# Loading the first key weights in the stage of the output projection, with one buffer for raw weights, and a three-place ring of modulation rows in the merge

## The chip, the cores and the metric

The program runs on the 8 cores of one Trainium2 chip, one copy of the same program on each. Cores 0 to 4 own the latent tokens (some 52 each), cores 5 to 7 the context tokens (some 43 each). No core waits for another. The metric is the device time of the slowest core in microseconds. Engines are PE (matrix products), PEld (its weight loads), ACT (ScalarE), DVE (VectorE), POOL (GpSimd) and SP, whose queue issues most of the DMAs.

## The reference, cut to what matters

Two trunk layers. Each has a mixer half and an expert half; the change lies at the border between the two. `norm2` and `peer_wq` belong to the second half:

```python
x = x + g1 * merge_out(mg, merge_heads(oa), ob, merge_heads(oc), wbr_l, wout_l)   # ends in y @ wout_l
h2 = rms_norm(x, norm2_l) * (1 + sc2) + sh2
x = x + g2 * peer(h2, pwq_l, psk_l, pu_l, pv_l)
# in peer, for each token:
q = (xt @ wq).reshape(t, PEER_HEADS, 2, PEER_DKEY // 2)
s1 = jnp.einsum('thd,nd->thn', q[:, :, 0], subkeys[0])
s2 = jnp.einsum('thd,nd->thn', q[:, :, 1], subkeys[1])
# top 16 of s1, of s2, and of their sums; softmax; gather experts; gelu; weighted sum
```

## The kernel before

All is float32. A product of matrices is made of three passes, high by high, low by high and high by low, so each weight is first split: ACT copies a raw unit into `w_high` (`high_unit`, L244, or L1807 in `key_scores`), and DVE or POOL subtracts it from the raw one into `w_low` (`low_unit`, L254, or L1796). A **unit** is 128 partitions x 2048 floats, 1 MB. Raw units lie in `w_raw`, which has RAW = 4 places; unit n goes to place n % 4 and its landing raises `landed[n % 4]`.

A layer runs as a row of stages. Each is an `nc.Block()`: every engine gets its own list of instructions, and all engines meet at a barrier when it ends. After each block SP clears the semaphores of the stage. In the order of the program, around the change:

- `merge`: 18 units of gate and branch weights, then the loads of the 4 units of `w_out` (`out_load`). In layer 0 it also loads 18 blocks of rows of `w_mod` through a ring `next_rows`, one for each unit (`load_modulation`, on SP), and DVE adds each into a sum (`add_modulation`). A load into the ring waits until the row that was there has been used, semaphore `used`.
- `out_project`: the products with `w_out` (`out_acc`), the last two units of it split here, then the gated sum into `x`. SP has no body in this stage.
- `norm` with `which` = 1: the norm in front of the experts. SP issues the load of the gain and then those of key units 0 to 3. ACT squares, takes the root, splits key unit 0 (high), modulates odd tiles, copies `h_hi`. POOL makes the low part of unit 0. DVE scales by the norm, modulates even tiles, makes `h_lo`. PE transposes. In layer 0 PE also sums columns into `ps_cols` (L305), and DVE copies the result (L521).
- `key_scores` (layer 0, two tiles of tokens) or `own_key_scores` (layer 1, one tile): SP issues the load of the subkeys and of units 4 to 7; PE makes the queries (`ps_q`), transposes the subkeys (`ps_sk`), and scores.

The work of an engine is in the order of the code; there is no scheduler. In layer 0 the loads of the keys go through `key_load`, which takes four DMAs of 256 KB for a unit, with rows of 1 KB; in layer 1 through `own_key_load`, one DMA of 1 MB, with rows of 2 KB. The order of the code in `merge` that matters for the ring is, on SP,

```python
sp.wait_ge(split, n - RAW + 1)
...                                   # load of unit n
for step in beside_units.get(n - RAW + 2, ()):
    load_modulation(sp, a, rows, steps, step, next_in, next_used)
```

and on DVE, for each unit, `low_unit` first and `add_modulation` last.

Of the kernel before, what the change touches and what calls it, by code (L numbers as in the profile page):

```python
# [21 lines left out]
F32R = mybir.dt.float32r  # L22
# [5 lines left out]
P = 128  # L28
D = 1024
KD = D // P  # L30
# [4 lines left out]
H = 4  # L35
DH = 128
# [18 lines left out]
NB = 3  # L55
BW = 512
# [3 lines left out]
NK = 128  # L60
# [6 lines left out]
RAW = 4  # L67
# [100 lines left out]
def sbuf(nc, name, shape, dt=F32):  # L168

    return nc.sbuf_tensor(f"{name}_{nc.next_id()}", shape, dt)  # L170
# [151 lines left out]


MERGE_STEPS = modulation_steps([(1, 0), (1, 1)])
MERGE_RING = 4


KEY_STEPS = modulation_steps([(1, 2), (0, 5), (1, 5)])
# [68 lines left out]
def norm(nc, b, a, l, which, load, landed, landings, tiles, scratch=None, rows=None, rows_in=()):  # L397
# [8 lines left out]
    NQ = len(tiles)  # L406

    rows_of = tiles[:SLOT_TILES] if pick else tiles
    with ExitStack() as ctx:
# [14 lines left out]
        if first:  # L424
            sums = [b.late_sums[:, i, :] for i in range(2)]
        with stage(nc, "squared", "dve_done", "rooted", "scaled", "turned", "h_done", "hi_done", "lo_done",
# [4 lines left out]
            @block.sync  # L431
            def _(sp):
                g = a["norm2" if which else "norm1"][l]
                if mix:
                    sp.dma_start(gain[:, :].rearrange("k (i r) -> k i r", i=4),
                                 g.rearrange("(i k r) -> k i r", i=4, k=KD)).then_inc(gain_in, 16)
                else:
                    sp.dma_start(gain[:, :], g.rearrange("(k p) -> k p", p=P)).then_inc(gain_in, 16)
                if first:
                    for n in range(FIRST_RING, len(FIRST_STEPS)):  # L440
                        load_modulation(sp, a, rows, FIRST_STEPS, n, rows_in, used)
                for n in range(RAW):
                    load(b, a, l, landed, sp, n)

            @block.gpsimd
            def _(pool):
# [127 lines left out]
def rotated_columns(l):  # L574
    return sum(n for jobs in rotary_turns(l) for _, _, n in jobs)
# [949 lines left out]
                        sum_everywhere(pe, b, pg[:, :], b.late_sums[:, 0, c * 512:c * 512 + 512]).then_inc(piece, 1)  # L1525


def out_project(nc, b, a, l, landed):

    qtiles = queries_of(l)  # L1530
    NQ = len(qtiles)
    with ExitStack() as ctx:
# [7 lines left out]
        with stage(nc, "high", "split", "multiplied", "gated", "added", "turned", "hi_done", "lo_done", "tile_done",  # L1540
                   also=landed) as (
                high, split, multiplied, gated, added, turned, hi_done, lo_done, tile_done), nc.Block() as block:
            @block.scalar
            def _(act):
                for n, g in enumerate(second_half):
                    high_group(act, tp, hhi, g, NQ, turned, hi_done, n)
                for n in range(OUT_AHEAD, OUT_UNITS):
                    high_unit(act, b, landed, multiplied, high, n, OUT_FIRST, landings=0)
# [1155 lines left out]
def program(nc, a):  # L2704
    RETIRED.clear()
    with ExitStack() as ctx:
# [19 lines left out]
        @contextmanager  # L2726
        def raw_units():
            with sbuf(nc, "w_raw", [P, RAW, UNIT], F32) as b.wraw:
                yield

        @contextmanager
        def split_units(high, low):
            b.spl, b.low_spl = high, low
            with sbuf(nc, "w_high", [P, high, UNIT], F32R) as b.whi, sbuf(nc, "w_low", [P, low, UNIT], F32R) as b.wlo:
                yield

        for l in range(DEPTH):
# [1 line left out]
            NQ = len(qtiles)  # L2739
            tiles = sorted({0, 1, *qtiles})  # L2740
            with sbuf(nc, "h_hi", [P, KD, len(tiles) * P], F32R) as b.hhi, \
                    sbuf(nc, "h_lo", [P, KD, len(tiles) * P], F32R) as b.hlo:
                with sbuf(nc, "y", [P, max(NQ * NB * BW, rotated_columns(l))]) as b.turn_scratch, \
                        sbuf(nc, "log_gamma", [P, 8]) as b.lg, sbuf(nc, "log_gamma_pairs", [P, 2, H // 2]) as b.lgp:

                    b.y = b.turn_scratch[:, 0:NQ * NB * BW].rearrange("p (t b n) -> p t b n", t=NQ, b=NB)
                    with raw_units(), ExitStack() as late:
                        if l == 0:
                            b.late_sums = late.enter_context(sbuf(nc, "late_sums", [P, 3, D]))
                        with early(nc) as merge_landed, early(nc) as out_landed:  # L2750
                            with sbuf(nc, "proj", [P, len(tiles), MIX_W]) as b.proj, \
                                    sbuf(nc, "cache_k", [P, 2, H, DH]) as b.kc, \
                                    sbuf(nc, "cache_v", [P, 2, H, DH]) as b.vc, early(nc, 2) as caches_in:

                                scratch = b.proj[:, :, :].rearrange("p t n -> p (t n)")
# [18 lines left out]
                with ExitStack() as late:  # L2774
                    b.slots = late.enter_context(sbuf(nc, "slots_t", [P, 5, NQ * P]))
                    with sbuf(nc, "best_keys", [P, NQ, 2 * PH, TOPK]) as b.best, \
                            sbuf(nc, "key_index", [P, NQ, 2 * PH, TOPK], U32) as b.index:
                        with raw_units():
                            if l:
                                with gather_buffers(nc, b), early(nc, GATHER_RING) as rows_u, \  # L2780
                                        early(nc, GATHER_RING) as rows_v:
                                    with split_units(3, 3), early(nc) as landed:
                                        norm(nc, b, a, l, 1, own_key_load, landed, 1, qtiles)
                                        own_key_scores(nc, b, a, l, landed, rows_u, rows_v)
                                    gather_experts(nc, b, a, l, rows_u, rows_v)
                                continue
                            with split_units(3, 3), early(nc) as landed:
                                norm(nc, b, a, l, 1, key_load, landed, 4, qtiles)
                                key_scores(nc, b, a, l, landed)
                    with early(nc, 4) as gates_out, \  # L2790
                            sbuf(nc, "gates_tile_0", [P, NK, P]) as b.gm0, \
                            sbuf(nc, "gates_tile_1_later", [P, 3 * NK // 4, P]) as b.gm1, \
                            early(nc, ROW_RING) as u_in, \
                            early(nc, ROW_RING) as v_in, early(nc, GATE_RING) as g_in:

                        def first_loads(sp):
                            for e in range(ROW_RING):
                                load_u(b, a, l, sp, e, u_in)
                                load_v(b, a, l, sp, e, v_in)
                            for e in range(GATE_RING):  # L2800
                                load_gates(b, sp, e, g_in, 1)

                        spread_gates(nc, b, gates_out, first_loads)
                        experts(nc, b, a, l, gates_out, u_in, v_in, g_in)
        final(nc, b, a)
        while RETIRED:
            RETIRED.pop().close()
# [36 lines left out]
```

## Time and profile before

| what | value |
|---|---|
| time, median of 3 runs | 1999.58 us (1994.27 to 2001.47) |
| time of the profiled execution | 1994.48 us |
| its span, slowest core (core 2) | 1992.9 us |
| spans of the other cores | 1966.0 to 1989.7 us |
| PE busy, core 2 | 1709.6 us (86%) |
| DVE, ACT, POOL busy | 1367.0, 795.6, 339.2 us |
| mean granted clock of PE, core 2 | 0.900 |

The median tells what a change is measured against. The profile is of one execution, and all times of single instructions are from it, in microseconds from the start of the span. Layer 0 runs to about 1430 us, most of it experts; layer 1 has one tile of tokens in the second half and takes the rest.

### The profile page before, as it was taken

What the parts mean: (1) busy time and instruction counts of PE and PEld (TensorE: products, weight loads), DVE (VectorE), ACT (ScalarE), POOL (GpSimd) and SP (SyncE); (2) the same over time, 40 slices, a digit from 0 to 9 for tenths busy, and PEclk for the clock granted to TensorE, in tenths of its full rate; (3) what the DMA queues carried; (4) which work ended last, traced back from release to release, by engine and by line L of the source; (5) the groups of instructions that cost most, each with busy time, mean ns of one, the idle gap of its engine ahead of it and who ended that gap; (6) DMA issues with size and microseconds to landing.
All of it is one profiled execution on the core that took longest, in us unless ns stands there. A gap on an engine that the chain in (4) does not pass through costs nothing. (4 is left out here: it accounts for less than half of the span.)

```text
span 1992.9 us, 24864 instructions; the slowest of 8 cores (1966.0 to 1992.9 us)
## 1 busy us (share of the span) xinstructions
PE 1709.6 (86%) x8893; PEld 1383.6 (69%) x8893; DVE 1367.0 (69%) x2319; ACT 795.6 (40%) x1203; POOL 339.2 (17%) x298
## 2 busy tenths in 40 slices
PE   2789668997898779999999999999989768656997
PEld 2667557877746669999999999999868656443332
DVE  5465765663997867787787778787556457696444
ACT  2223534333206744544554455445344356421001
POOL 0350020002417500000000000000023110035552
PEclk7789967997988989999999999999989869787999
DMA  9884354647450799999989898998177149517995
GB/s 276 210 226 126 92 181 150 245 154 138 109 180 1 220 270 256 258 232 243 229 223 233 223 222 221 233 217 222 39 219 225 49 129 288 176 55 248 321 325 217
DMA packets 264411, 392.74 MB, mean 197 GB/s; under 512 B 23937, under 2 KB 173729, under 8 KB 264161
## 3 DMA queue, kind: packets, MB, share of 16 engines
q1 hardware_dynamic: 215249, 319.27, 58.6%
q0 software_dynamic: 16400, 56.16, 8.7%
q10 hardware_dynamic: 32640, 15.74, 4.1%
q8 instruction: 71, 1.16, 0.3%
q14 instruction: 51, 0.42, 0.1%
HBM read 371.43 MB, written 21.71 MB: 197 GB/s over the span
## 5 line engine op out<-in xcount | busy, mean ns | idle before, releaser
L230 PE MATMUL ps_act<-h_hi,u_hi 128*128 128x256 f32 x1024 | 292.1, 285 | 18.7 <-DVE u_lo L2501 18.7
L231 PE MATMUL ps_act<-h_lo,u_hi 128*128 128x256 f32 x1024 | 292.3, 285 | 0.0
L232 PE MATMUL ps_act<-h_hi,u_lo 128*128 128x256 f32 x1024 | 292.1, 285 | 0.0
L244 ACT ACTIVATE w_high<-w_raw 128x2048 fp32r<-128x2048 f32 x93 | 177.9, 1915 | 270.2 <-PE proj_acc L232 127.5
L254 DVE TENSOR_TENSOR w_low<-w_raw,w_high 128x2048 fp32r<-128x2048 f32 x86 | 203.7, 2374 | 88.3 <-ACT w_high L244 49.9
L254 POOL TENSOR_TENSOR w_low<-w_raw,w_high 128x2048 fp32r<-128x2048 f32 x7 | 33.7, 4808 | 1149.1 <-ACT w_high L244 1149.1
L230 PEld LDWEIGHTS ps_act<-h_hi,u_hi 128*128 128x128 f32 x1024 | 198.5, 194 | 23.9 <-DVE u_lo L2501 19.0
L2520 DVE TENSOR_TENSOR v_lo<-gates_tile,v_hi 128x1024 fp32r<-128x1024 f32 x128 | 156.8, 1225 | 75.0 <-ACT v_hi L2481 75.0
L231 PEld LDWEIGHTS ps_act<-h_lo,u_hi 128*128 128x128 f32 x1024 | 198.7, 194 | 4.8
L230 PE MATMUL expert_acc<-v_hi,w_hi 128*128 128x512 f32 x512 | 200.9, 392 | 0.1
L231 PE MATMUL expert_acc<-v_lo,w_hi 128*128 128x512 f32 x512 | 200.8, 392 | 0.0
L232 PE MATMUL expert_acc<-v_hi,w_lo 128*128 128x512 f32 x512 | 199.2, 389 | 0.0
L232 PEld LDWEIGHTS ps_act<-h_hi,u_lo 128*128 128x128 f32 x1024 | 198.6, 194 | 0.0
L2496 DVE STREAM_TRANSPOSE gates_tile<-gates_tile 128x1024 f32<-128x1024 f32 x128 | 158.2, 1237 | 13.1 <-PEq L2244 13.1
L2501 DVE TENSOR_TENSOR u_lo<-gates_tile,u_hi 128x1024 fp32r<-128x1024 f32 x128 | 156.4, 1223 | 1.3 <-ACT u_hi L2458 1.0
L230 PE MATMUL proj_acc<-w_high,h_hi 128*128 128x512 f32 x296 | 125.1, 423 | 32.3 <-DVE w_low L254 16.8
L2458 ACT ACTIVATE u_hi<-gates_tile 128x1024 fp32r<-128x1024 f32 x128 | 134.9, 1054 | 11.0 <-DVE gates_tile L2496 11.0
L2481 ACT ACTIVATE v_hi<-gates_tile 128x1024 fp32r<-128x1024 f32 x128 | 135.4, 1058 | 2.7 <-issue 0.6
L2473 ACT ACTIVATE w_hi<-gates_tile 128x256 fp32r<-128x256 f32 x128 | 53.5, 418 | 189.7 <-PE expert_acc L232 185.9
L2628 DVE CUSTOM_DVE_ANT_0 products<-w_raw,ps_token 128x1024 f32<-128x1024 f32 x52 | 63.5, 1221 | 90.6 <-PE ps_token L2650 51.4
L231 PE MATMUL proj_acc<-w_low,h_hi 128*128 128x512 f32 x296 | 124.0, 419 | 0.0
L232 PE MATMUL proj_acc<-w_high,h_lo 128*128 128x512 f32 x296 | 123.6, 418 | 0.0
(384 smaller groups left out, 3429.6 us busy)
## 6 DMA issues: line engine op xcount, KB each, us to landing
w_raw<-w_in_in SPq DMA_DIRECT2D x64, 1024.0 KB, 8.6
gates_tile<-peer_u_in SPq DMA_DIRECT2D x512, 128.0 KB, 5.3
gates_tile<-peer_v_in SPq DMA_DIRECT2D x128, 512.0 KB, 6.1
w_raw<-w_mod_in SPq DMA_DIRECT2D x32, 512.0 KB, 4.8
gates_tile<-gate_scratch ACTq DMA_DIRECT2D x120, 128.0 KB, 5.6
w_raw<-w_branch_in SPq DMA_DIRECT2D x12, 1024.0 KB, 6.6
proj<-w_mod_in SPq DMA_DIRECT2D x16, 512.0 KB, 7.6
late_rows<-w_mod_in SPq DMA_DIRECT2D x16, 512.0 KB, 13.0
```

Of the source, the lines that this page charges most:

```text
L230: pe.matmul(out, ah, bh, start=first, stop=False, skip_group_check=True)
L231: pe.matmul(out, ah, bl, start=False, stop=False, skip_group_check=True)
L232: return pe.matmul(out, al, bh, start=False, stop=last, skip_group_check=True)
L244: act.activation(b.whi[:, n % b.spl, :], b.wraw[:, raw, :], ACT.Copy).then_inc(high, 1)
L254: dve.tensor_tensor(b.wlo[:, n % b.low_spl, :], b.wraw[:, (n + first) % RAW, :], b.whi[:, n % b.spl, :].bitcast(F32), ALU.subtract).then_i ...
L2458: act.activation(uhi[:, e % 2, :], u_t[:, e % 2, :], ACT.Copy).then_inc(u_high, 1)
L2473: act.activation(whi[:, e % 2, :], wt[:, e % 2, :], ACT.Copy).then_inc(w_high, 1)
L2481: act.activation(vhi[:, e % 2, :], v[:, e % ROW_RING, :], ACT.Copy).then_inc(v_high, 1)
L2496: dve.transpose(u_t[:, e % 2, :].rearrange("p (k m c) -> p m k c", m=4, c=32), u[:, e % ROW_RING, :].rearrange("p (m k c) -> p m k c", m=4 ...
L2501: dve.tensor_tensor(ulo[:, e % 2, :], u_t[:, e % 2, :], uhi[:, e % 2, :].bitcast(F32), ALU.subtract)\
L2520: dve.tensor_tensor(vlo[:, e % 2, :], v[:, e % ROW_RING, :], vhi[:, e % 2, :].bitcast(F32), ALU.subtract).then_inc(v_low, 1)
L2628: dve.tensor_tensor_reduce(prod[:, :], b.u_ring[slot], xb[:, q % 2].rearrange("p c n -> p (c n)"), 1.0, 0.0, ALU.mult, ALU.add, accum_out= ...
```

## The change

Three edits. First, `out_project` gets a body for SP. It issues the loads of key units 0 to 3: units 2 and 3 at once, since their places in `w_raw` are free, and units 0 and 1 after the two splits of `w_out` units that lie in places 0 and 1. `norm` no longer issues them for `which` = 1. Second, `w_raw` is opened once around both halves of the layer up to the end of the key scores, so it stays at one address; the landing semaphores of the keys are opened there too, and to make room the memory of the cached keys (`b.kc`) and of the slots (`b.slots`) becomes one tile. Third, `MERGE_RING` goes from 4 to 3. The core of the diff:

```diff
-MERGE_RING = 4
+MERGE_RING = 3
...
# norm, body of SP
-                for n in range(RAW):
-                    load(b, a, l, landed, sp, n)
+                if which == 0:
+                    for n in range(RAW):
+                        load(b, a, l, landed, sp, n)
...
-def out_project(nc, b, a, l, landed):
+def out_project(nc, b, a, l, landed, key_load, key_landed):
...
+            @block.sync
+            def _(sp):
+
+                held = [(n + OUT_FIRST) % RAW for n in range(OUT_AHEAD, OUT_UNITS)]
+                for n in range(RAW):
+                    if n not in held:
+                        key_load(b, a, l, key_landed, sp, n)
+                for i, n in enumerate(held):
+                    sp.wait_ge(split, i + 1)
+                    key_load(b, a, l, key_landed, sp, n)
...
# program
+                    sbuf(nc, "h_lo", [P, KD, len(tiles) * P], F32R) as b.hlo, ExitStack() as late:
+                hold = late.enter_context(sbuf(nc, "slots_t", [P, max(2 * H * DH, 5 * NQ * P)]))
+                b.kc = hold[:, 0:2 * H * DH].rearrange("p (i h d) -> p i h d", i=2, h=H)
+                b.slots = hold[:, 0:5 * NQ * P].rearrange("p (i n) -> p i n", i=5)
+                with raw_units(), early(nc) as key_landed:
...
-                                out_project(nc, b, a, l, out_landed)
+                                out_project(nc, b, a, l, out_landed, (key_load, own_key_load)[l], key_landed)
```

`held` is [0, 1] (OUT_FIRST is 18 % 4 = 2). What this moves shows on SP alone. In layer 0, from the last load of the merge to the first ones of the key scores, SP had (`L203` are the clears of semaphores, `L1744` is `key_load`, branches end and begin stages):

```order
L1361 DMA w_raw<-w_out_in 128x4x512
L279 DMA next_rows<-w_mod_in 128x1024
L1404 UNCONDITIONAL_BRANCH
L203 ISA x36
L431 UNCONDITIONAL_BRANCH
L435 DMA norm_gain<-norm_in 8x4x32
L1744 DMA w_raw<-peer_wq_in 32x8x256 x16
L430 UNCONDITIONAL_BRANCH
L203 ISA x18
L1781 UNCONDITIONAL_BRANCH
L1783 DMA subkeys<-peer_subkeys_in 128x2x128
```

And SP of the changed kernel at the same place, whose lines are numbered one to twelve higher:

```order
L1362 DMA w_raw<-w_out_in 128x4x512
L279 DMA next_rows<-w_mod_in 128x1024
L1405 UNCONDITIONAL_BRANCH
L203 ISA x22
L1544 UNCONDITIONAL_BRANCH
L1756 DMA w_raw<-peer_wq_in 32x8x256 x16
L1543 UNCONDITIONAL_BRANCH
L203 ISA x13
L431 UNCONDITIONAL_BRANCH
L435 DMA norm_gain<-norm_in 8x4x32
L430 UNCONDITIONAL_BRANCH
L203 ISA x18
```

The 16 DMAs of key units 0 to 3 moved ahead of the end of the output projection and of the load of the gain; 22 clears now stand in front of them. In layer 1 SP of the changed kernel reads, from the loads of `w_out` to those of units 4 to 7:

```order
L1362 DMA w_raw<-w_out_in 128x4x512 x4
L1405 UNCONDITIONAL_BRANCH
L203 ISA x22
L1544 UNCONDITIONAL_BRANCH
L1929 DMA w_raw<-peer_wq_in 128x4x512 x4
L1543 UNCONDITIONAL_BRANCH
L203 ISA x13
L431 UNCONDITIONAL_BRANCH
L438 DMA norm_gain<-norm_in 8x128
L430 UNCONDITIONAL_BRANCH
L203 ISA x18
L2012 UNCONDITIONAL_BRANCH
```

There the four DMAs moved in the same way, from behind `norm_gain` to the output projection. PE, DVE, ACT and POOL execute the same instructions in the same order as before, and the number of DMAs is the same.

## Rows read from the trace of the kernel before

**Rows 1.** The page's busy times: engine, us, share of the span, instructions.

```profile
PE 1709.6 (86%) x8893; PEld 1383.6 (69%) x8893; DVE 1367.0 (69%) x2319; ACT 795.6 (40%) x1203; POOL 339.2 (17%) x298
```

**Rows 2.** Timeline, norm of layer 0: start, duration, engine, line, work, [idle before <-releaser].

```profile
460.43 0.20 ACT L458 ACTIVATE norm_stats<-norm_stats 128x2 f32<-128x2 f32 x1
461.31 1.42 DVE L491 TENSOR_SCALAR norm_scratch<-x,norm_stats 128x1024 f32<-128x1024 f32 x2
...
465.59 6.82 PE L305 MATMUL ps_cols<-ones,gates 128*128 128x1 f32 x32
465.75 1.91 ACT L244 ACTIVATE w_high<-w_raw 128x2048 fp32r<-128x2048 f32 x1 [5.12 <-DMA w_raw<-peer_wq_in]
467.57 2.88 ACT L466 ACTIVATE norm_scratch<-ps_norm,mod_cols,norm_scale 128x128 f32<-128x128 f32 x8
467.74 4.52 POOL L254 TENSOR_TENSOR w_low<-w_raw,w_high 128x2048 fp32r<-128x2048 f32 x1 [197.38 <-ACT w_high L244]
470.30 2.03 ACT L479 ACTIVATE h_hi<-norm_scratch 128x1024 fp32r<-128x1024 f32 x2
471.42 3.05 DVE L507 TENSOR_TENSOR h_lo<-norm_scratch,h_hi 128x1024 fp32r<-128x1024 f32 x2 [4.58 <-ACT h_hi L479]
```

**Rows 3.** Timeline of SP's queue, layer 0, norm and start of the key scores.

```profile
458.01 12.75 SPq L1744 DMA_DIRECT2D w_raw<-peer_wq_in  x16
476.46 0.38 SPq L1783 DMA_DIRECT2D subkeys<-peer_subkeys_in  x1
```

**Rows 4.** Waits, 456 to 600 us: who <- for what: us, times, longest.

```profile
PE ps_sk L1886 <- DMA subkeys<-peer_subkeys_in: 2.8, 1, 2.8
```

**Rows 5.** The tile subkeys, both layers' loads, layer 0's the longer.

```profile
DMA to landing us min/median/max: 2.3/4.6/6.9
```

**Rows 6.** Timeline, norm of layer 1, ACT, DVE and POOL.

```profile
1724.54 0.20 ACT L458 ACTIVATE norm_stats<-norm_stats 128x1 f32<-128x1 f32 x1
...
1727.94 2.64 DVE L513 TENSOR_SCALAR norm_scratch<-ps_norm,norm_scale,mod_cols 128x128 f32<-128x128 f32 x8 [2.07 <-PE ps_norm L537]
1728.59 1.91 ACT L244 ACTIVATE w_high<-w_raw 128x2048 fp32r<-128x2048 f32 x1 [3.85 <-DMA w_raw<-peer_wq_in]
1730.57 4.50 POOL L254 TENSOR_TENSOR w_low<-w_raw,w_high 128x2048 fp32r<-128x2048 f32 x1 [114.45 <-ACT w_high L244]
1731.76 4.39 DVE L507 TENSOR_TENSOR h_lo<-norm_scratch,h_hi 128x1024 fp32r<-128x1024 f32 x1 [1.18 <-ACT h_hi L479]
```

**Rows 7.** The page's group of unheld subtractions of 128x1024 on DVE.

```profile
L2520 DVE TENSOR_TENSOR v_lo<-gates_tile,v_hi 128x1024 fp32r<-128x1024 f32 x128 | 156.8, 1225 | 75.0 <-ACT v_hi L2481 75.0
```

**Rows 8.** Timelines, projection of layer 0: DVE reading PSUM beside POOL.

```profile
102.75 6.88 POOL L634 TENSOR_TENSOR proj<-proj,cst 128x1024 f32<-128x1024 f32 x2
...
107.69 1.21 DVE L652 TENSOR_SCALAR proj<-proj_acc 128x1024 f32<-128x1024 f32 x1
```

**Rows 9.** Stretches: length, busy us of PE, PEld, DVE, ACT, POOL, clock, DMA share, GB/s.

```profile
430.00:457.00 27.00, 25.05 (x104) 20.29 (x104) 11.40 (x12) 4.99 (x5) 0.00 (x0) 0.94 0.00 1
...
484.00:488.00 4.00, 4.00 (x24) 4.00 (x23) 0.00 (x0) 0.25 (x1) 0.00 (x0) 0.59 1.13 205
```

**Rows 10.** Splits of w_out: tile w_raw (duration min/median/max, first, last start), layer 1's timeline.

```profile
L254 DVE TENSOR_TENSOR w_low<-w_raw,w_high x7: 2274/2283/2293, 400.1 to 445.4; 128x2048 fp32r<-128x2048 f32 x7
...
1708.66 2.29 DVE L254 TENSOR_TENSOR w_low<-w_raw,w_high 128x2048 fp32r<-128x2048 f32 x1 [1.11 <-ACT w_high L244]
...
1714.94 2.28 DVE L254 TENSOR_TENSOR w_low<-w_raw,w_high 128x2048 fp32r<-128x2048 f32 x1
...
1721.08 0.69 DVE L1560 TENSOR_TENSOR x<-x,gated_out 128x512 f32<-128x512 f32 x1
```

**Rows 11.** DMA issues, 400 to 480 us: KB each, median us to landing.

```profile
w_raw<-peer_wq_in SPq DMA_DIRECT2D x20, 256.0 KB, 9.6
```

**Rows 12.** Timeline, key scores of layer 0: sums of the best keys.

```profile
518.01 4.67 DVE L1631 TENSOR_TENSOR sums<-best_keys 128x64 f32<-128x64 f32 x8
```

**Rows 13.** Waits, 1620 to 1705 us, the merge of layer 1.

```profile
ACT w_high L244 <- DMA w_raw<-w_in_in: 10.1, 5, 3.4
```

More of the change, by code:

```diff
@@ L2741, in program @@
             with sbuf(nc, "h_hi", [P, KD, len(tiles) * P], F32R) as b.hhi, \
[L2742 to L2747, printed above, removed]
+                    sbuf(nc, "h_lo", [P, KD, len(tiles) * P], F32R) as b.hlo, ExitStack() as late:
[3 more added lines that the diff above has]
+                with raw_units(), early(nc) as key_landed:
+                    with sbuf(nc, "y", [P, max(NQ * NB * BW, rotated_columns(l))]) as b.turn_scratch, \
+                            sbuf(nc, "log_gamma", [P, 8]) as b.lg, \
+                            sbuf(nc, "log_gamma_pairs", [P, 2, H // 2]) as b.lgp, ExitStack() as sums:
+                        b.y = b.turn_scratch[:, 0:NQ * NB * BW].rearrange("p (t b n) -> p t b n", t=NQ, b=NB)
                         if l == 0:
-                            b.late_sums = late.enter_context(sbuf(nc, "late_sums", [P, 3, D]))
+                            b.late_sums = sums.enter_context(sbuf(nc, "late_sums", [P, 3, D]))
                         with early(nc) as merge_landed, early(nc) as out_landed:
                             with sbuf(nc, "proj", [P, len(tiles), MIX_W]) as b.proj, \
-                                    sbuf(nc, "cache_k", [P, 2, H, DH]) as b.kc, \
                                     sbuf(nc, "cache_v", [P, 2, H, DH]) as b.vc, early(nc, 2) as caches_in:
@@ L2771, in program @@
                                 merge(nc, b, a, l, merge_landed, out_landed)
-                                out_project(nc, b, a, l, out_landed)
-                with ExitStack() as late:
-                    b.slots = late.enter_context(sbuf(nc, "slots_t", [P, 5, NQ * P]))
+                                out_project(nc, b, a, l, out_landed, (key_load, own_key_load)[l], key_landed)
                     with sbuf(nc, "best_keys", [P, NQ, 2 * PH, TOPK]) as b.best, \
                             sbuf(nc, "key_index", [P, NQ, 2 * PH, TOPK], U32) as b.index:
[L2778 to L2804, printed above, removed]
@@ new lines, in program @@
+                        if l:
+                            with gather_buffers(nc, b), early(nc, GATHER_RING) as rows_u, \
+                                    early(nc, GATHER_RING) as rows_v:
+                                with split_units(3, 3):
+                                    norm(nc, b, a, l, 1, own_key_load, key_landed, 1, qtiles)
+                                    own_key_scores(nc, b, a, l, key_landed, rows_u, rows_v)
+                                gather_experts(nc, b, a, l, rows_u, rows_v)
+                            continue
@@ new lines, in program, with first_loads @@
+                        with split_units(3, 3):
+                            norm(nc, b, a, l, 1, key_load, key_landed, 4, qtiles)
+                            key_scores(nc, b, a, l, key_landed)
+                with early(nc, 4) as gates_out, \
+                        sbuf(nc, "gates_tile_0", [P, NK, P]) as b.gm0, \
+                        sbuf(nc, "gates_tile_1_later", [P, 3 * NK // 4, P]) as b.gm1, \
+                        early(nc, ROW_RING) as u_in, \
+                        early(nc, ROW_RING) as v_in, early(nc, GATE_RING) as g_in:
+                    def first_loads(sp):
+                        for e in range(ROW_RING):
+                            load_u(b, a, l, sp, e, u_in)
+                            load_v(b, a, l, sp, e, v_in)
+                        for e in range(GATE_RING):
+                            load_gates(b, sp, e, g_in, 1)
+                    spread_gates(nc, b, gates_out, first_loads)
+                    experts(nc, b, a, l, gates_out, u_in, v_in, g_in)
```

## The prediction

> **What bounds the kernel now.** I first read the page's busy times: PE is busy 86% of the span of the slowest core [rows 1]. So over the whole program PE sets the time. But the change touches only the border between the two halves of each layer, and there the averages say nothing. So the second view is the timeline of the norm stages, the third the waits on DMAs in and behind them, the fourth the DMA share of the stage that the loads move to.
>
> In the norm of layer 0 the root ends at 460.63, and the next instruction of ACT, the high part of key unit 0, starts at 465.75, 5.12 us later, released by the landing of the key weights [rows 2]. Everything behind it on ACT is late: the modulation of tile 1 (467.57 to 470.45), the two copies of `h_hi` (to 472.33). DVE's two `h_lo` follow and end at 474.47. The reader is to see a second thing there: two `h_lo` took 3.05 us, where one of the kind takes 1.225 us elsewhere [rows 7]. The first started at 471.42 beside POOL's split, which ran to 472.26. In layer 1 it is plainer: `h_lo` took 4.39 us, 1731.76 to 1736.15, beside POOL's split of 1730.57 to 1735.07; 1.1 us after POOL was done it ended [rows 6]. So DVE, reading two tensors from SBUF, stood until POOL was through. The late landing is paid through ACT in layer 0 and through POOL in layer 1.
>
> Behind the norm of layer 0 the PE waits 2.8 us for the subkeys [rows 4], which took 6.9 us to land; in layer 1 the same load took 2.3 us [rows 5]. In layer 0 it was issued at 476.46 [rows 3], behind 4 MB of key weights still under way, whose DMAs took 9.6 us each to land at the median [rows 11].
>
> **The change part by part.**
>
> *Do the loads arrive in time when moved?* The DMA engines have share 0.00 from 430 to 457 us, the whole output projection of layer 0 [rows 9]. SP issued 16 DMAs in 12.75 us, 0.80 each [rows 3]. It has no other work there but 22 clears, which have no row; I give them 1.5 us. Then units 2 and 3 are issued from about 431.5 to 438, unit 0 by about 441, unit 1 after the last split, 445.4 + 2.3 = 447.7, so by 450.9 [rows 10]. With 9.6 us to land [rows 11], unit 0, which the norm needs at 460.65, is there at about 451, so the clears may take 9 us more than I give them before they cost anything; unit 1 is needed only in the key scores. SP reaches the barrier ahead of PE, which works until about 456. In layer 1 the two splits end at 1710.95 and 1717.22, and the stage at 1721.77 [rows 10]: unit 0 is issued at about 1711, lands by 1721 and is needed at 1724.76; SP has 4.5 us for the last issue, which took 0.80 in layer 0. So both waits of ACT on key weights go, and the moved issues cost nothing, covered by PE's 25 busy us of 27 in layer 0 [rows 9]. Were that cover gone, 16 issues would be 12.75 us on the path.
>
> *Layer 0, norm.* ACT's high part starts at 460.65 and ends at 462.56, POOL's split runs from about 462.64 to 467.16. ACT then waits only for the transposes, which end at about 465.8, since PE goes on to the column sums at 465.59. Modulation 465.9 to 468.8, `h_hi` twice to 470.8, second `h_lo` 1.2 us later, about 472.1. What is late next: PE's column sums, 465.59 + 6.82 = 472.41 [rows 2], which the last copy of the stage waits for. So the stage ends on them, against `h_lo` at 474.47 before: **2.06 us** gained. Bounds: 0 if ACT gives back nothing, 2.4 if the sums went faster.
>
> *Layer 0, subkeys.* The load is issued some 2 us earlier, at 474.4, with an empty queue. At 2.3 us [rows 5] it is there at 477, while PE's first query lasts to about 478.5. The wait of **2.8 us** goes [rows 4]. Bounds: 0 and 2.8. PE ran its next query at a granted clock of 0.59 [rows 9], part at 1.2 GHz, after the 2.8 us of idleness. Without the gap it could run it wholly at 2.4 GHz, gaining 4 x 0.41 = 1.6 us at most, or stay low throughout, losing 4 x (0.59/0.5 - 1) = 0.7. I take 0, nearer the middle.
>
> *Layer 1, norm.* High part 1724.76 to 1726.67, POOL 1726.75 to 1731.25. DVE's modulation (1727.94 to 1730.58) reads PSUM and one row of scalars. Is it held by POOL as `h_lo` was? The nearest row is a copy of 1024 columns from PSUM on DVE beside a POOL instruction over two SBUF tensors: 1.21 us [rows 8], no longer than the unheld subtraction of 1024 [rows 7]. Not held. Then `h_hi` ends at 1731.73 as before, POOL is through by then, and `h_lo` takes 1.225 instead of 4.39: **3.17 us** gained. Its bounds are 0 (modulation held until 1731.25) and 3.17.
>
> *The ring of 3.* SP loads row block s after split s + 1 has been counted; the wait is for block s - 3, which DVE adds at unit s - 1. On DVE that add stands ahead of `low_unit` of unit s. So when SP is past its wait on the split, the wait on the ring is already met: cost 0 for all 15 blocks that have one. A ring of 2 would wait for an add behind the split, about 1.2 us each by the nearest row of 1024 columns [rows 7], 16 x 1.2 = 20 us on SP if nothing hid it; this is what stands one place away.
>
> *One address for `w_raw`, `b.kc` and `b.slots` in one tile.* No instruction more; stages are separated by barriers, so no new wait: 0.
>
> Sum: 2.06 + 2.8 + 3.17 = 8.0 us. Against the profiled execution's own 1994.48 us that gives 1986.5. It was 0.26% below the median of the runs shown; so against the median 1999.58 I predict **1991.6 us**, 0.40% less. What a measurement of this kernel can tell from no change is about 0.5%, 10 us. So a real gain is forecast that counts as "within 0.5%".
>
> **A rule against the row.** The row says that DVE reading PSUM isn't held and DVE reading two SBUF tensors is. The second scaling of the norm (tile 1 of L491, about 462.02 to 462.73 [rows 2]) reads one SBUF tensor, and takes 0.71 us for 1024 columns where the subtraction takes 1.225. The Trainium skill (GPSIMD Engine Reference, "Key points") says that POOL contends with DVE also for instructions in a two-port performance mode, and VectorE: DVE Perf Modes ("Mode 2x_2P") puts a float32 tensor_scalar from SBUF in that mode. By that rule this scaling would be held if POOL came first. By the rows alone the sum is 8.0; by the rule it is 8.0 too as long as the scaling starts first, and else 3.8, the second rival.
>
> **The rivals.**
>
> 1. *POOL's split, now early, holds DVE's modulation as well.* Layer 1: modulation 1731.25 to 1733.9, `h_hi` (1.0 us) to 1735.0, `h_lo` to 1736.2: nothing gained. Layer 0: DVE stands until 467.16, with it the scale for ACT, so ACT modulates to 470.2, `h_hi` to 472.2, `h_lo` to 473.5: 1.0 gained. With the subkeys 3.8: **1995.8**. For it: the 4.39 us [rows 6]. Against it: [rows 8].
>
> 2. *POOL's split comes in front of the second scaling in layer 0.* The margin is 462.64 - 462.02 = 0.6 us. If it is lost, the scaling waits to 467.16, transposes end near 469.8, the column sums at 476.6, which is 2.1 later than before, not 2.06 earlier: 8.0 - 4.2 = 3.8, again **1995.8**.
>
> 3. *More than the sum.* The low clock behind the gap (1.6) and the hold of the sums of best keys: they take 4.67 us beside a split of POOL [rows 12], and a DVE that comes at another phase may escape most of it, say 4. 8.0 + 1.6 + up to 4 = 13.6: **1986.0**. Against it: PE, ACT and POOL are all paced by the same queries, so phases should shift together.
>
> 4. *The shift is taken up again.* Some later wait on a DMA, such as the rows of `w_mod` at the end of the key scores, ends when it ended before: only layer 1's 3.2 is left, or nothing: **1996 to 1999.6**. Against it: PE has no waits on DMAs there beside the subkeys.
>
> 5. *Slower.* The cores are up to 27 us apart in span. A core that is ahead now loads its 4 MB while a slower one is still in the merge of layer 1, the one place that is fed by DMA (10.1 us of waits for `w_in` [rows 13]). If the two share bandwidth, and those waits double, 10.1 are lost and 8.0 gained: 2.1 slower, **2001.7**. It decides from a growth of 80% in those waits. Against it: before, too, cores loaded keys while others merged, only less in step.
>
> **How the numbers follow.** Forecast 0.54, rivals 1 and 2 together 0.14, rival 3 0.16, rival 4 0.10, rival 5 0.06. Likeliest: 1991.6. The range goes from rival 3's end with some scatter of the runs, 1984, to rival 5's, 2001; the forecast's own is 1988 to 1995. Faster by over 0.5% means below 1989.6: most of rival 3, and the forecast where the scatter of the runs (0.2% to either side) helps, together 0.31. Slower by over 0.5%, above 2009.6: part of rival 5 and what I haven't thought of, 0.05. Within 0.5%: 0.64.
>
> **What would show it.** In the profile after: `peer_wq` loads between 431 and 451 and between 1706 and 1718, DMA share above 0 in the output projection; ACT's high part right behind the root in both norms; L513 still 2.64 us; `h_lo` of layer 1 near 1.2 us; no wait of PE for the subkeys; the stage of the output projection as long as before; no longer waits of SP or of DVE on `next_rows` in the merge. L513 above 3 us would be rival 1, L491 near 5 us rival 2, more DMA waits in layer 1's merge rival 5. The forecast is wrong if the key scores of layer 0 start 2 us sooner but end when they did.

## The result, and the profile after

The changed kernel took 1987.95 us at the median of its runs, the kernel before 2001.47 beside it. The ratio of the two is **0.9943, with a 95% interval of 0.9918 to 0.9969**: 0.57% less, some 11.4 us (0.0057 x 2001.47), and with the interval 6 to 16 us. The forecast was 1991.6 us and 0.40% less. Disturbed runs, in which one half of the chip ran at a lower clock, are left out of every ratio here, and e1_ring_only, e8_split_first and the four e9 runs had too few others for one.

The profiled execution took 1985.61 us. I read it in the order in which the prediction's steps stand. First the page's busy times, the answer to [rows 1]:

```profile
PE 1692.0 (85%) x8893; PEld 1368.2 (69%) x8893; DVE 1367.1 (69%) x2319; ACT 797.8 (40%) x1203; POOL 343.0 (17%) x298
```

The same instructions on each engine; PE is busy 17.6 us less. A matmul takes longer at a lower clock, and the granted clock was 0.900 on the slowest core before (core 2), 0.908 on the slowest after (core 5) and 0.931 on the best after. These are single executions and different cores, so the 17.6 us are no measure of the change; the stretches below are.

Next the stage of the output projection in layer 0, columns as in [rows 9], and the DMA issues in it, as in [rows 11]; the slowest core after is core 5:

```profile
423.00:450.00 27.00, 24.65 (x104) 20.05 (x104) 11.80 (x13) 4.93 (x4) 0.00 (x0) 0.94 0.81 156
```

```profile
w_raw<-peer_wq_in SPq DMA_DIRECT2D x16, 256.0 KB, 6.2
```

The DMA share went from 0.00 to 0.81, PE's busy time and clock stayed as in [rows 9], and each DMA lands in 6.2 us, where the same 16 took 10.5 at the median on core 2 before (the 9.6 of [rows 11] takes in four DMAs of unit 4). The stage is as long as it was: from its first product to the first square of the norm 25.4 us in either kernel, means over the cores of three and four profiles. The timeline of the norm of layer 0 behind it answers to [rows 2] and [rows 3]:

```profile
424.92 17.92 SPq L1756 DMA_DIRECT2D w_raw<-peer_wq_in  x16
...
453.61 0.21 ACT L459 ACTIVATE norm_stats<-norm_stats 128x2 f32<-128x2 f32 x1
453.72 1.90 ACT L244 ACTIVATE w_high<-w_raw 128x2048 fp32r<-128x2048 f32 x1
...
454.50 1.42 DVE L492 TENSOR_SCALAR norm_scratch<-x,norm_stats 128x1024 f32<-128x1024 f32 x2
455.69 4.59 POOL L254 TENSOR_TENSOR w_low<-w_raw,w_high 128x2048 fp32r<-128x2048 f32 x1 [184.60 <-ACT w_high L244]
...
457.39 2.64 DVE L514 TENSOR_SCALAR norm_scratch<-ps_norm,norm_scale,mod_cols 128x128 f32<-128x128 f32 x8 [1.41 <-PE ps_norm L538]
...
458.56 3.92 PE L305 MATMUL ps_cols<-ones,gates 128*128 128x1 f32 x32
458.82 2.92 ACT L467 ACTIVATE norm_scratch<-ps_norm,mod_cols,norm_scale 128x128 f32<-128x128 f32 x8 [3.20 <-PE ps_norm L538]
461.59 2.04 ACT L480 ACTIVATE h_hi<-norm_scratch 128x1024 fp32r<-128x1024 f32 x2
462.72 2.36 DVE L508 TENSOR_TENSOR h_lo<-norm_scratch,h_hi 128x1024 fp32r<-128x1024 f32 x2 [2.69 <-ACT h_hi L480]
```

The 5.12 us between root and high part are gone. ACT now waits for the transposes alone (3.20), POOL is through at 460.28 and the two `h_lo` take 2.36 us, where they took 3.05. The norm of layer 1, against [rows 6]:

```profile
1709.66 1.90 ACT L244 ACTIVATE w_high<-w_raw 128x2048 fp32r<-128x2048 f32 x1
...
1711.63 4.50 POOL L254 TENSOR_TENSOR w_low<-w_raw,w_high 128x2048 fp32r<-128x2048 f32 x1 [112.41 <-ACT w_high L244]
1712.96 2.64 DVE L514 TENSOR_SCALAR norm_scratch<-ps_norm,norm_scale,mod_cols 128x128 f32<-128x128 f32 x8 [2.07 <-PE ps_norm L538]
...
1716.78 1.23 DVE L508 TENSOR_TENSOR h_lo<-norm_scratch,h_hi 128x1024 fp32r<-128x1024 f32 x1 [1.18 <-ACT h_hi L480]
```

`h_lo` went from 4.39 to 1.23 us. DVE's modulation, reading PSUM, ran wholly beside POOL's split and still took 2.64 us.

Then the first two queries of layer 0. Here the start of PE's last product of the first query, of the transposes of the subkeys and of the first scores tell everything. Before, on core 2:

```profile
480.14 0.41 PE L232 MATMUL ps_q<-h_hi,w_low 128*128 128x256 f32 x1
483.39 0.44 PE L1886 MATMUL ps_sk<-cst,subkeys 128*128 128x128 f32 x2 [2.83 <-DMA subkeys<-peer_subkeys_in]
...
487.96 0.69 PE L1879 MATMUL ps_s<-subkeys_t,queries 128*128 128x128 f32 x4
```

After, on core 5, the one core of eight that still waited:

```profile
469.79 0.28 PE L232 MATMUL ps_q<-h_hi,w_low 128*128 128x256 f32 x1
470.52 0.44 PE L1898 MATMUL ps_sk<-cst,subkeys 128*128 128x128 f32 x2 [0.45 <-DMA subkeys<-peer_subkeys_in]
...
473.67 0.61 PE L1891 MATMUL ps_s<-subkeys_t,queries 128*128 128x128 f32 x4
```

From `ps_sk` to the first scores, the second query, PE took 4.57 us before and 3.15 after. Two windows over just these stretches, the columns those of [rows 9], the first from before, the second from after:

```profile
483.40:488.00 4.60, 4.60 (x27) 4.60 (x28) 0.00 (x0) 0.38 (x1) 0.00 (x0) 0.64 1.13 206
```

```profile
470.50:473.70 3.20, 3.17 (x27) 3.18 (x28) 0.00 (x0) 0.39 (x1) 1.75 (x1) 1.00 1.10 212
```

The same products at a granted clock of 0.64 and of 1.00: before, most of them at 1.2 GHz behind 2.83 us of idleness, after, all at 2.4 GHz. Core 2 isn't typical in one thing: the products behind its gap began 0.12 us apart, which is 2.4 GHz, and fell to 0.21 us apart some 1.2 us later. On the other 23 cores of the three profiles of the kernel before they began at 0.21 us.

### The profile page after: what moved, and what is told of

It is laid out like the page before. It is cut to its first block and busy times, and to the rows that moved or that the text cites. A ratio compares the mean times of both kernels' runs of the same rounds, so it can differ in the third digit from the quotient of the medians.

```text
span 1984.1 us, 24862 instructions; the slowest of 8 cores (1953.7 to 1984.1 us)
## 1 busy us (share of the span) xinstructions
PE 1692.0 (85%) x8893; PEld 1368.2 (69%) x8893; DVE 1367.1 (69%) x2319; ACT 797.8 (40%) x1203; POOL 343.0 (17%) x298
```

## The experiments

One table serves them all. It gives the lengths of stretches in us, means over the 8 cores of one profiled execution, measured between starts of the same instructions in every kernel: from the first high part of the merge of layer 0 to the first square of the norm (merge 0); from there to ACT's first high part in the key scores (norm 0); to the second copy of queries (queries); PE's sums over rows of `w_mod` behind the last score, to the end of the stage (row sums); the norm of layer 1 (norm 1); and the mean span. In e8_split_first both norms are counted from the high part that stands ahead of their squares, and merge 0 ends there.

| kernel | merge 0 | norm 0 | queries | row sums | norm 1 | span |
|---|---|---|---|---|---|---|
| before | 153.64 | 17.96 | 12.97 | 52.22 | 14.57 | 1980.5 |
| e9_before_first | 152.05 | 18.14 | 13.60 | 52.31 | 14.72 | 1986.3 |
| e9_before_second | 151.07 | 17.94 | 13.43 | 52.60 | 14.90 | 1978.6 |
| changed | 149.33 | 15.93 | 8.35 | 54.58 | 11.28 | 1968.4 |
| e5_changed_again | 150.20 | 15.81 | 8.07 | 55.61 | 11.25 | 1969.5 |
| e9_changed_first | 151.79 | 15.97 | 8.11 | 54.43 | 11.33 | 1978.6 |
| e9_changed_second | 150.94 | 15.72 | 8.14 | 53.09 | 11.27 | 1975.8 |
| e1_ring_only | 154.06 | 18.15 | 13.38 | 54.57 | 14.55 | 1981.0 |
| e2_layer0_only | 155.44 | 15.80 | 8.18 | 54.00 | 14.78 | 1980.0 |
| e3_layer1_only | 155.87 | 17.92 | 12.99 | 53.61 | 11.33 | 1980.4 |
| e4_memory_only | 155.23 | 18.01 | 12.82 | 52.73 | 14.71 | 1986.3 |
| e6_subkeys_late | 150.85 | 15.83 | 14.68 | 51.57 | 11.31 | 1977.4 |
| e7_busy_pe | 151.26 | 15.86 | 7.96 | 53.67 | 11.29 | 1967.9 |
| e8_split_first | 151.77 | 18.91 | 8.28 | 56.73 | 14.52 | 1976.3 |

**e1_ring_only.** The kernel before with the short ring alone.

```diff
-MERGE_RING = 4
+MERGE_RING = 3
```

> The kernel before with a ring of 3 rows in the merge and nothing else. My theory: the wait on the ring is always met, so the merge and output projection of layer 0 are as long as before (149 to 156 us on the eight cores, by how long each core's granted clock dips) and DVE waits no longer for next_rows; ratio 1.000 within its interval. Rival, from the profile after, where that stretch is 4.3 us shorter in the mean over the cores (149.3 against 153.6): the smaller ring or the other place of the tiles makes the merge faster; then this run shows about 149 too, on nearly all cores.

It gave a median of 2039.35 us over four runs, with no ratio; the lowest was 1997.87. So the whole time decides nothing. The merge took 154.06 us, where the three profiles of before have 151.1 to 153.6 and the next three kernels, all with the ring of 3, 155.2 to 155.9. Alone this doesn't clear the ring, since e1 to e4 ran on one chip on which before has no profile; e9 below sets both rings side by side on one chip. The waits do more. On the slowest core DVE waited 0.3 us for rows in the whole merge of layer 0 and SP 0.3 us for a place in the ring, where in before they waited 1.7 and 1.1 us:

```profile
DVE gates L296 <- DMA next_rows<-w_mod_in: 0.3, 1, 0.3
...
SPq L279 <- DVE gates L294: 0.3, 1, 0.3
```

Nothing is to be seen of the 20 us that the prediction gave a ring of 2.

**e2_layer0_only.** The changed kernel with the early loads in layer 0 alone; in layer 1 the norm issues them as before.

```diff
-                if which == 0:
+                if which == 0 or l != 0:
...
+                if l != 0:
+                    return
```

> The changed kernel, but in layer 1 the loads of the key weights are issued in the norm again. Theory: layer 0's norm lasts 15.5 to 16.2 us and the first two queries 7.8 to 9.0, as in the profile after; the norm of layer 1 is back at 14.2 to 14.7 us with its h_lo at 4.4 us. The sums of modulation rows in layer 0, from the first of them to the end of the stage, take about 55 us as after, if it is the earlier arrival in layer 0 that leaves PE at 1.2 GHz for longer in them. Rival: that length is chance, and most cores are back at 51. Time about 0.2% below before.

Ratio 0.9957 (0.9928 to 0.9986). Norm 0 and the queries are as short as in the changed kernel, norm 1 as long as in before: the stretches are independent. The row sums took 54.00 us, between the two expectations.

**e3_layer1_only.** The same with `l != 1`.

```diff
-                if which == 0:
+                if which == 0 or l != 1:
...
+                if l != 1:
+                    return
```

> The changed kernel, but in layer 0 the loads of the key weights are issued in the norm again. Theory: layer 1's norm lasts 11.2 to 11.4 us with h_lo at 1.2 us, and layer 0 is as before: norm 17.7 to 18.5 us, first two queries 12.4 to 13.7, and the sums of modulation rows 51.2 us on most cores, 4 us less than after. Time about 0.15% below before. Rival: the row sums take 55 us here as well, so the loss has another cause than the earlier arrival.

Ratio 0.9963 (0.9932 to 0.9994). Norm 1 is 3.3 us shorter, norm 0 and the queries as before. 3.3 us are 0.17%; the interval holds that and more. The row sums missed the theory: 53.61 us, with three cores over 54, though layer 0 has no early loads here.

**e4_memory_only.** The changed kernel with no early loads: one address for `w_raw`, the shared tile and the ring of 3 are what is left.

```diff
-                if which == 0:
+                if which == 0 or l != -1:
...
+                if l != -1:
+                    return
```

> The changed kernel's memory layout and ring of 3, with the loads of the key weights issued in the norms of both layers as before. Theory: every stage as before, ratio 1.000 within its interval, and the merge of layer 0 between 149 and 156 us by the clock. Rival: the layout itself shortens the merge to 149 us on all cores; then some 4 us of the gain of the change come from it.

Ratio 0.9992 (0.9971 to 1.0014). Norm 0, the queries, norm 1 and the row sums are like before; the merge, 155.23, is as long as in the other three kernels that ran on this chip. This is the run that clears the ring and the layout: by the interval they cost together no more than 0.14%.

**e5_changed_again.** The changed kernel, beside e6 to e8 on one chip.

> The changed kernel once more, beside the next three. Theory: the merge and output projection of layer 0 last 154 to 156 us in the mean of the cores, as in the four kernels with the same merge that ran since; the 149 of the first profile was the granted clock of that execution. Norm of layer 0 15.9, first queries 8.3, norm of layer 1 11.3 us. Sums of modulation rows anywhere from 51 to 59. Time 0.5% (10.2 us) below before. Rival: 149 again on nearly all cores, so the early loads do shorten the merge.

Ratio 0.9907 (0.9888 to 0.9927) from five runs, a further 0.36% below the first measurement, with norm 0, the queries and norm 1 the same to 0.3 us. So 7 us of it have no place in the stages that the change touches. The merge, expected at 154 to 156 us, took 150.20: that leans to the rival, and e9 was run for it. Two cores, 0 and 1, ran their whole key stage at a granted clock of 0.79, which lifts the mean of the row sums to 55.6; the other six have 52.6.

**e6_subkeys_late.** The load of the subkeys goes behind the four DMAs of key unit 4.

```diff
-                sp.dma_start(sk[:, :, :], a["peer_subkeys"][l]...).then_inc(keys_in, 16)
...
+                    if n == RAW:
+                        sp.dma_start(sk[:, :, :], a["peer_subkeys"][l]...).then_inc(keys_in, 16)
```

> The changed kernel, but in the key scores of layer 0 the load of the subkeys is issued behind the four DMAs of key unit 4. It takes the wait for the subkeys and the clock behind it apart. Theory: the load lands 3 us or more later, PE waits 2 to 4 us for it as before the change, and then runs its second query at the low clock, so the first two queries take 12 to 13 us instead of 8.3: all of the 4.6 us gained there came from the subkeys, 2.8 of wait and 1.8 of clock. Rival: PE waits some 3 us but the second query runs at full clock, so the stretch takes about 11; then the 1.8 us came from the earlier start and not from the missing gap.

Ratio 0.9973 (0.9948 to 0.9998). Its timeline on core 1, SP's queue and PE:

```profile
461.26 1.82 SPq L1756 DMA_DIRECT2D w_raw<-peer_wq_in  x4
463.12 0.45 SPq L1799 DMA_DIRECT2D subkeys<-peer_subkeys_in  x1
...
469.47 0.69 PE L1899 MATMUL ps_sk<-cst,subkeys 128*128 128x128 f32 x2 [5.27 <-DMA subkeys<-peer_subkeys_in]
```

One unit of 1 MB in front of the 128 KB is enough for a wait of 5.27 us, 3.8 to 5.8 over the cores, more than the 2 to 4 expected, and the second query takes 4.39 to 5.58 us where it takes 3.08 to 3.53 in the changed kernel. The two queries are 6.6 us longer (14.68 against 8.07): about 5 of idleness and 1.7 of clock. That is the theory that an idle PE pays twice, put to the test from the other side; the rival, a second query at full clock, falls on all eight cores. The whole time is 0.66% above that of e5_changed_again, some 13 us, twice what the stretch shows.

A shorter wait did not cost the clock. Six profiles have the late loads of layer 0 (before three times, e1, e3 and e4), 48 cores. Two of these waited under 2.2 us, and theirs are the only ones whose second query ran as fast as in the changed kernel, in 3.15 us: core 6 of e3_layer1_only behind 1.65 us, and core 2 of e4_memory_only:

```profile
479.85 0.44 PE L1900 MATMUL ps_sk<-cst,subkeys 128*128 128x128 f32 x2 [2.18 <-DMA subkeys<-peer_subkeys_in]
...
483.00 0.61 PE L1893 MATMUL ps_s<-subkeys_t,queries 128*128 128x128 f32 x4
```

The other 46 waited 2.7 us or more and took 4.4 to 5.6.

**e7_busy_pe.** PE gets products without use (of 256 columns, into the bank of the subkeys) where it waits for the last two scores, 12 and 16 of them.

```diff
+                def keep_busy(count):
...
+                        pe.matmul(tp[:, 0:TQ], b.hhi[:, 0, 0:P], b.hhi[:, 0, 0:TQ], start=True, stop=True,
+                                  skip_group_check=True)
...
+                    if g == G - 1:
+                        keep_busy(12)
...
+                keep_busy(16)
```

> The changed kernel with 28 products on PE whose results nobody reads, placed where PE waits for DVE at the end of the key scores of layer 0 (12 ahead of the last score but one, 16 ahead of the last). Theory: PE is idle for some 5 us there, and the granted clock falls to 1.2 GHz behind that idleness, for 3 to 9 us, just when the sums of modulation rows begin; without the idleness these sums take 51 us or less, nearer 48, on every core instead of 51 to 59, and the kernel is 2 to 6 us faster than the changed one. Rival: the clock falls for another cause (at some time after long work), the sums take 51 to 59 as before, and the products cost their own time, about 1 us.

The question was why the row sums are longer in the changed kernel, 53.1 to 55.6 us against 52.2 to 52.6 in before. PE of core 2 in e5_changed_again, from the last scores on:

```profile
519.70 1.19 PE L1891 MATMUL ps_s<-subkeys_t,queries 128*128 128x128 f32 x4 [2.22 <-DVE scores_rest L1854]
520.69 3.62 PE L1914 MATMUL ps_q<-w_raw,condition_rows 128*128 128x512 f32 x4
524.24 3.78 PE L1918 MATMUL ps_q<-w_raw,ones 1*128 1x512 f32 x4
```

And with the fillers, core 2 of e7_busy_pe:

```profile
526.15 2.15 PE L1904 MATMUL ps_sk<-h_hi 128*128 128x256 f32 x16
528.37 0.68 PE L1891 MATMUL ps_s<-subkeys_t,queries 128*128 128x128 f32 x4
528.88 1.88 PE L1924 MATMUL ps_q<-w_raw,condition_rows 128*128 128x512 f32 x4
530.70 1.98 PE L1928 MATMUL ps_q<-w_raw,ones 1*128 1x512 f32 x4
```

The same products take 3.62 and 3.78 us behind PE's waits, 1.88 and 1.98 behind fillers. On six cores the row sums took 50.3 us, the shortest of any kernel; on cores 0 and 1 63 to 64, where the whole key stage ran at a lowered clock, as on the same two cores of e5_changed_again (65.0 and 64.3). So the clock makes the length of this stretch: granted 1.00 in it on those six cores, 0.76 and 0.77 on the two, 0.89 to 0.97 on all cores of the changed kernel but two. But the 51 us or less were expected on every core and the kernel 2 to 6 us faster; the whole time, ratio 0.9953 (0.9922 to 0.9983), was not better than that of e5_changed_again, 0.9907. A better kernel it isn't.

**e8_split_first.** ACT makes the high part of unit 0 ahead of the squares of the norm, so that POOL's split surely runs before DVE's scaling: the second rival, forced.

```diff
+                if which == 1:
+                    for n in range(NORM_AHEAD):
+                        high_unit(act, b, landed, None, high, n, landings=landings - 1)
...
-                for n in range(NORM_AHEAD):
-                    high_unit(act, b, landed, None, high, n, landings=landings - 1)
+                if which == 0:
+                    for n in range(NORM_AHEAD):
+                        high_unit(act, b, landed, None, high, n, landings=landings - 1)
```

> The changed kernel, but in the norms in front of the experts ACT makes the high part of key unit 0 ahead of the squares instead of behind the root, since the unit has landed by then. It tests which DVE instructions POOL's split holds. If only instructions that read two tensors from SBUF are held, the squares come 1.9 us later and nothing else: both norms take 1.9 us longer, 17.8 and 13.2 us, and the small operations and the scaling of the norm on DVE take what they took (0.15 and 0.75 us each). If the scaling of 1024 columns from SBUF by a row of scalars is held too, it starts or ends only when POOL is through, 4.5 us behind the end of the high part: POOL is busy from about 2.0 to 6.5 us after the start of the norm, and the scaling of layer 1 would have run from 4.9 to 5.6, so it ends 1 us or more later and takes over 1.5 us; then layer 1's norm is 14 us or more.

Median 2016.63 us over five runs, lowest 1989.88, no ratio. The timeline is what it was run for. Core 0, norm of layer 0:

```profile
447.27 4.51 POOL L254 TENSOR_TENSOR w_low<-w_raw,w_high 128x2048 fp32r<-128x2048 f32 x1 [185.81 <-ACT w_high L244]
...
449.30 2.50 DVE L491 TENSOR_SCALAR norm_stats<-norm_stats 128x2 f32<-128x2 f32 x1 [4.32 <-ACT norm_scratch L459]
451.83 0.20 ACT L462 ACTIVATE norm_stats<-norm_stats 128x2 f32<-128x2 f32 x1 [1.26 <-DVE norm_stats L491]
```

And of layer 1:

```profile
1718.59 4.50 POOL L254 TENSOR_TENSOR w_low<-w_raw,w_high 128x2048 fp32r<-128x2048 f32 x1 [110.25 <-ACT w_high L244]
...
1719.58 0.15 DVE L491 TENSOR_SCALAR norm_stats<-norm_stats 128x1 f32<-128x1 f32 x1 [3.28 <-ACT norm_scratch L459]
...
1721.37 2.26 DVE L496 TENSOR_SCALAR norm_scratch<-x,norm_stats 128x1024 f32<-128x1024 f32 x1
...
1725.77 2.64 DVE L518 TENSOR_SCALAR norm_scratch<-ps_norm,norm_scale,mod_cols 128x128 f32<-128x128 f32 x8 [2.07 <-PE ps_norm L542]
```

In layer 1 the scaling, 0.75 us in the changed kernel, takes 2.26 and ends 0.54 us after POOL's 1723.09. In layer 0 an operation on two columns, 0.17 us in the changed kernel, takes 2.50 and ends 0.02 us after POOL's 451.78. All eight cores show both, to 0.01 us. The norms took 18.9 and 14.5 us, where 17.8 and 13.2 were expected if only instructions with two SBUF tensors were held. The Trainium skill says both halves of this rule: VectorE: DVE Perf Modes ("Mode 2x_2P") puts a float32 tensor_scalar from SBUF on both read ports, and GPSIMD Engine Reference ("Key points") has such an instruction contend with POOL. The trace agrees, with 2.26 for 0.75 us. It shows too that the operation on a single column, at 1719.58, isn't held (0.15 us).

**e9, four kernels.** Merge 0 was 4.3 us shorter after than before, as large as any gain forecast, in a stage that the change leaves alone but for its ring. Both kernels, unchanged, ran twice each on one chip, in turn.

> The kernel before, unchanged, on the same chip as the three below, for the length of one stretch: the merge and output projection of layer 0, mean over the cores. It was 153.6 us before and 149.3 with the change, though all engines execute the same instructions there but for the moved loads. Theory: the granted clock of an execution or of a chip makes it; then this kernel shows anything from 149 to 156, with no gap to the changed one. Rival: the change shortens the merge, then this one shows 153 to 155.

> The changed kernel, unchanged. Theory: the same stretch lies anywhere in 149 to 156 us, as in the kernel before on this chip. Rival: 149 to 151, and some 4 us under the kernel before in both pairs.

> The kernel before a second time. Theory: differs from its first time by up to 4 us. Rival: again 153 to 155.

> The changed kernel a second time. Theory: differs from its first time by up to 4 us. Rival: again 149 to 151. Both expect the norm of layer 0 at 15.9 us, the first two queries at 8.2 and the norm of layer 1 at 11.3, where the kernel before has 18.0, 13.0 and 14.6.

Merge 0: 152.05 (before), 151.79 (changed), 151.07 (before), 150.94 us (changed). The rival falls; the pairs differ by 0.3 and 0.1 us. The ring of 3 costs the merge nothing here either. Over all profiles of kernels with the same merge (changed, e2 to e8) the stretch lies between 149.3 and 155.9. Norm 0, the queries and norm 1 came out within 0.6 us of what was expected. The profiled executions took 2002.96 and 1994.35 us in before, 1997.61 and 1992.81 in the changed kernel.

## Why the prediction was right, and what was mis-sized

Means of the three profiles of before against the four of the changed kernel: norm 0 18.01 to 15.86, queries 13.33 to 8.17, norm 1 14.73 to 11.28, row sums 52.38 to 54.43. The gains are 2.15, 5.16 and 3.45, together 10.8 us. The row sums are 2.05 longer, which would leave 8.7, but that this comes of the change is not shown (below). The forecast's sum was 8.0, the measurement 11.4 with an interval of 6 to 16. The mechanism was right; one term of the sum was not. With 8.7 the sum would look better than its terms were, and that would be luck.

- *Loads arrive in time, moved issues cost nothing.* Right. 16 issues took 17.92 us from 424.92, the waits for the two splits among them, all within PE's work, and ended 7.3 us before the norm on every core; what I gave the clears was not critical.
- *Norm of layer 0, 2.06.* Right, 2.15 measured. The step said that the column sums end the stage. That is so on 11 of the 32 cores of the changed kernel, where PE runs them at the lower clock (6.8 us) and they end 0.3 us behind `h_lo`; on the other 21 `h_lo` ends the stage, as on core 5 at 465.08, where the sums took 3.92. The prediction had both ends 0.3 us apart (472.1 and 472.41), so the size holds on either kind of core, though the path that it named does not.
- *Subkeys, 2.8.* A little small: the wait was 2.7 to 3.8 over the cores of before, and PE's gap between the two queries fell from 3.25 us to about none, means over the 24 cores of three profiles of before and the 32 of four of the changed kernel. I read the one core of the page, whose 2.83 us was among the shortest. The landing took 2.1 to 4.3 us over the 32 cores, 2.7 in the mean, not the 2.3 of one core's layer 1 throughout, so that on five cores 0.3 to 0.7 us of wait are left.
- *Clock of the second query, 0.* **This step failed.** The term was bounded by -0.7 and +1.6, and I took 0 as "nearer the middle". Measured over all cores the second query went from 4.95 to 3.15 us: **+1.8**, above the upper bound, since on ten of the 24 cores of before all or nearly all of it ran at the lower clock (5.4 to 5.6 us), while the bound came from a core on which it did so in part (0.59, and 0.64 over the whole query). e6_subkeys_late brings the gap back and the lost clock with it. The 0.59 in the window behind the 2.8 us of idleness was the row to trust. The other bound, a PE that stays low without the gap, came true nowhere: even cores of the changed kernel whose first query ran wholly at the lower clock took 3.08 to 3.53 us for the second.
- *Norm of layer 1, 3.17.* Right, 3.45 measured; DVE reading PSUM isn't held, as the row of the projection said.
- *Ring and memory, 0.* Right, by e4_memory_only and the merges of e9. In the changed kernel's profile DVE waited 1.4 us for rows and SP 0.3 for the ring, no longer than before.
- *No gain comes back.* The prediction had no term for it. The row sums are 2.05 us longer, 1.4 without the two cores of e5_changed_again at 0.79, and 1.3 between the e9 pairs on one chip. In the four profiles of the changed kernel 22 of 32 cores took over 54 us for them, in the three of before 5 of 24. That their length is clock, e7_busy_pe shows. That the early loads bring it about is not shown: without early loads in layer 0 they took 54.57 (e1), 53.61 (e3) and 52.73 (e4), with them 54.00 (e2) on the same chip. Whether this gain comes back stays open.

The rivals. The first needed the modulation above 3 us: it is 2.64 in both norms. The second needed POOL ahead of the second scaling: its mechanism is real, as e8_split_first shows, but both scalings end at 455.92 and POOL starts at 455.69, when the second had begun: they overlap by 0.23 us and neither is longer for it. On all 32 cores of the four profiles POOL starts 0.53 us behind the start of the second scaling, where the prediction had 0.6. The third has two parts: its clock part came true (1.8, given as 1.6), its sums of the best keys didn't, for they still take 4.67 us. The fourth, a shift taken up later, could be at most the 2.05 us of the row sums; its price was 4.8 to 8. Of the fifth not even the sign is shown: ACT's waits for `w_in` in the merge of layer 1 were 7.8, 8.9 and 10.4 us in the three profiles of before and 10.0, 10.3, 11.2 and 9.0 in the four of the changed kernel, means over the cores. The row of core 5, against [rows 13]:

```profile
ACT w_high L244 <- DMA w_raw<-w_in_in: 10.6, 6, 3.4
```

The stretch from that merge to the norm went from 90.6 to 91.1 us, means over three and four profiles, so some 0.5 us of it reached the path, if any.

Within 0.5% was given 0.64, faster than that 0.31; 0.57% came out, just in the second, and the interval of 0.31% to 0.82% holds both. What lies between the 8.7 to 10.8 us of the stages and the measured 11.4 is within the interval; of the larger 0.93% of e5_changed_again, some 18.6 us, about 8 have no place in the stages. The mean span fell by 8.8 us from the three profiles to the four, and by 5.3 between the e9 pairs; but the profiles' mean spans differ from one to the next by up to 10 us for one and the same kernel, so it stays open whether anything more is behind it.

## What to carry to other kernels

A wait of PE is worth its length and the clock behind it: here 3.3 us of gap cost another 1.8 in the products that followed, while waits of 1.65 and 2.18 us on two cores cost only themselves. So price both, and read them on all cores. A small load that PE needs soon goes in front of the large ones in the queue. When a load is moved early, ask what the split that it releases will run beside: in these runs DVE's modulation from PSUM was not held by POOL's split, its subtraction and scaling of 1024 columns from SBUF were, if POOL was running first.

## What the runs showed that was not expected

- POOL's split holds DVE's operation on two columns as it holds one on 1024: 2.50 us for 0.17, and ACT's root behind it had to wait 1.26 us for it (e8_split_first).
- The row sums have a few lengths rather than a spread: near 50.3, 51.3, 54.7 and 55.2 us on 48 of 56 cores of before and changed, within 0.35 us, one piece of code at different granted clocks.
- 1 MB ahead of it in the queue made a load of 128 KB land after 5.8 to 6.5 us instead of 2.1 to 4.3 (the cores of e6_subkeys_late against those of the changed kernel); behind 4 MB, in before, it was 6.3 to 7.0.
